# Layers' token products in paired units of 512 moving columns, another order of query blocks, and softmax biases by two scalar instructions

## The edit

**Pairs.** Two chunks of token units lie side by side: `raw_both`, `wh_both`, `wl_both` are [128, 2, 2048], and `raw[u]` and so on are views of them. A pair of units is two chunks, so 512 output columns. One token pass is now 12 matmuls of 512 moving columns, 256 from each chunk, and a unit of the pair covers two token blocks, not four. The first unit's passes handle token blocks 0 and 1, the second's 2 and 3. The second block of a unit starts half a pass behind the first (`PASS_STEPS`): pass 0 is the first four steps of block 0 (bank 0), pass 1 is two steps of block 1 and two of block 0, pass 2 the next such, pass 3 the last four steps of block 1. There are six pairs in a layer: keys, queries, values, z0, z1, and the first two output chunks.

**Quarters.** The weights of a pair are converted by quarters (512 columns of both chunks): ScalarE copies one (`next_quarter`), GpSimd subtracts it (`split_pair`). During the second unit of a token pair TensorE signals `quarter_used` as it is done with quarters 0 and 1; quarters 2 and 3 follow the pair's last pass. Convolution and query units, which keep the old shape, convert by halves (`half_high`). TensorE waits for `quarter_low`, `half_split`, and `w_ready`.

**Other parts.** Query blocks go 0, 3, 2, 1. The bias operation of a step is two operations of 128x1. Keys, values and gates are stored by token block with 512 contiguous columns, and their readers follow. The sums of the last norm share one start and stop flag between two token blocks.

```diff
+PAIR0, PAIRS, TURNED_PAIRS = L_CONV, 6, (0, 2)
+QUERY_BLOCKS = (0, 3, 2, 1)
+PASS_STEPS = (((0, (0, 1, 2, 3)),), ((1, (0, 1)), (0, (4, 5))), ((1, (2, 3)), (0, (6, 7))), ((1, (4, 5, 6, 7)),))
+QW = CW // 4
...
-    qb, h = TB - 1 - s // HEADS, s % HEADS
+    qb, h = QUERY_BLOCKS[s // HEADS], s % HEADS
...
+            def split_pair(n, separate):
+                for f in range(4):
+                    cols = slice(f * QW, f * QW + QW)
+                    pool.wait_ge(quarter_high[0], 4 * n + f + 1)
...
+                    last = nc.gpsimd.tensor_tensor(wl_both[:, :, cols], raw_both[:, :, cols],
+                                                   wh_both[:, :, cols].bitcast(F32), ALU.subtract)
+                    if f % 2 == 0:
+                        last.then_inc(quarter_low, 1)
+                    else:
+                        last.then_inc(half_split if f == 1 else w_ready, 2)
...
+                def next_quarter(unit, f):
+                    if f < 2:
+                        used = (unit - unit0 - PAIR0) // 2
+                        act.wait_ge(quarter_used, 2 * (4 * l + (0, None, 1, 2, 3)[used]) + f + 1)
+                    cols = slice(f * QW, f * QW + QW)
+                    for u in range(2):
+                        act.wait_ge(raw_landed[u], 16 * ((unit + 1) // 2) + 16)
+                    nc.scalar.activation(wh_both[:, :, cols], raw_both[:, :, cols], ACT.Copy
+                                         ).then_inc(quarter_high[0], 1)
...
+                        if p >= 2:
+                            empty(kind, j, p - 2)
+                        if j % 2:
+                            for f in ((), (0,), (1,), (2, 3))[p]:
+                                next_quarter(unit0 + PART0[kind] + j, f)
...
+                    for b, ks in PASS_STEPS[p]:
+                        if ks[0] == 0:
+                            pe.wait_ge(banks_free[(unit - 1) % 2], emptied(unit - 1, b))
+                        if u == 0 and b == 0:
+                            for f in range(ks[0] // 2, ks[-1] // 2 + 1):
+                                pair_ready(unit, f)
+                        last = token_steps(2 * u + b, b, ks)
+                        if ks[-1] == KT - 1:
+                            last.then_inc(tile_done, 1)
+                        elif u and b == 1:
+                            last.then_inc(quarter_used, 1)
+
+                def token_steps(tb, bank, ks):
+                    cols = slice(tb * P, tb * P + P)
+                    dst = ps[:, bank].rearrange("p (a c) -> p a c", a=2)
+                    for k in ks:
+                        w = slice(k * 256, k * 256 + 256)
+                        nc.tensor.matmul(dst, xh[:, k, cols], wh_both[:, :, w], start=(k == 0), stop=False)
...
-                    if s in (0, 2):
-                        u = s // 2
+                    if s in (0, HEADS):
+                        u = s // HEADS
...
-                    nc.vector.tensor_tensor(nbias[:, s % 2], smax[:, s % 2], nrq[:, qb, 2 * h:2 * h + 2], ALU.mult
-                                            ).then_inc(bias_ready, 1)
+                    for m in range(2):
+                        ins_ = nc.vector.tensor_scalar(nbias[:, s % 2, m:m + 1], smax[:, s % 2, m:m + 1],
+                                                       nrq[:, qb, 2 * h + m:2 * h + m + 1], None, ALU.mult)
+                        if m == 0:
+                            link(ins_)
+                    ins_.then_inc(bias_ready, 1)
```

More of the change, by code:

```diff
@@ L342, in build @@
         seam_tmp = sem("seam_tmp")
+        quarter_high = [sem(f"quarter_high{u}") for u in range(2)]
+        quarter_low = sem("quarter_low")
+        quarter_used = sem("quarter_used")
         tile_done = sem("tile_done")
@@ L699, in empty @@
                     last = (stage, j) == ("z", L_Z - 1)
-                    if t and not last:
+                    if t and stage == "conv" and j < 2:
                         take_high(unit + 2)
@@ L708, in empty, with half_high @@
                     else:
-                        dst = {"k": k_tok, "v": v, "z": zg}[stage][:, 2 * t:2 * t + 2, 256 * j:256 * j + 256]
-                        bank = bank.rearrange("p (b c) -> p b c", b=2)
+                        tb, c0 = 2 * (j % 2) + t, j // 2 * WIDTH
+                        dst = {"k": k_tok, "v": v, "z": zg}[stage][:, tb, c0:c0 + WIDTH]
+                    if t == 0 and stage in ("conv", "q") and unit >= unit0 + 2:
+                        half_high(unit + 2, t)
                     nc.scalar.activation(dst, bank, func).then_inc(banks_free[u], 1)
-                    if t and last:
-                        take_high(unit + 2)
+                    if t == 1 and stage in ("conv", "q") and unit >= unit0 + 2:
+                        half_high(unit + 2, t)
+                def half_high(chunk, half):
+                    u = chunk % 2
+                    cols = slice(2 * half * QW, 2 * half * QW + 2 * QW)
+                    act.wait_ge(raw_landed[u], 16 * (chunk // 2) + 16)
+                    nc.scalar.activation(wh[u][:, cols], raw[u][:, cols], ACT.Copy).then_inc(quarter_high[u], 2)
+                def next_quarter(unit, f):
[3 more added lines that the diff above has]
+                    cols = slice(f * QW, f * QW + QW)
+                    for u in range(2):
+                        act.wait_ge(raw_landed[u], 16 * ((unit + 1) // 2) + 16)
+                    nc.scalar.activation(wh_both[:, :, cols], raw_both[:, :, cols], ACT.Copy
+                                         ).then_inc(quarter_high[0], 1)
                 def mix_highs(j):
```

97 lines of the change are left out of this document (59 added, 38 removed).

## The computation

```python
h = rms_norm(x, norm_g[l]) * (1.0 + scale[:, None]) + shift[:, None]
gq, gk, gv, glr, gz, dq, dk, dv, dz = split_columns(h @ w_in[l])
gqkv = silu(causal_depthwise_conv(concatenate([gq, gk, gv]), conv_w[l]))
o_gla = gla_branch(gq, gk, gv, glr, gz, ...)    # gated linear attention, times silu(gz)
# diff_branch: 4 heads, 2 maps each, query blocks of 128, keys up to the query's chunk
s = einsum('bqhmd,bkhmd->bhmqk', q_block, k); s = where(mask, s, -inf)
p = softmax(s); attn = p[:, :, 0] - lam * p[:, :, 1]
o_diff = rms_norm(einsum('bhqk,bkhe->bqhe', attn, v), g_out) * (1.0 - lam_init) * silu(dz)
x = x + gate[:, None] * (concatenate([o_gla, o_diff]) @ w_out[l])
```

## The kernel as it stood

| | |
|---|---|
| median of 3 runs | 1777.86 us (1777.24 to 1780.52) |
| profiled execution | 1776.4 us |
| its span | 1774.6 us |
| mean granted TensorE clock | 0.996 of full speed |
| TensorE matmul (PE) busy | 1734.1 us, 98% of the span |
| TensorE weight load (PEld) busy | 1442.9 us, 81% |
| VectorE (DVE), ScalarE (ACT), GpSimd (POOL) busy | 756.3, 657.4, 736.3 us |

### One profiled run, no edit

The page is one execution under the profiler, slowest core; times in us unless marked ns, Lnnn a source line. Parts: engine busy times, 40 slices in busy tenths (PEclk is TensorE's granted clock), DMA queues, the critical chain, the costliest instruction groups (busy, mean ns, idle before and its releaser), DMA issues.

```text
span 1774.6 us, 23199 instructions
## 1 busy us (share of the span) xinstructions
PE 1734.1 (98%) x9109; PEld 1442.9 (81%) x9109; DVE 756.3 (43%) x900; ACT 657.4 (37%) x823; POOL 736.3 (41%) x315
## 2 busy tenths in 40 slices
PE   5999999999999999999999999999999999999997
PEld 2687898788898888888889888888888888888886
DVE  4646656576657433332332634541223433333222
ACT  4333663553564433333333322322223333333221
POOL 2233234243233444444444445444444444444442
PEclk9999999999999999999999999999999999999998
DMA  8542124222112322222223322222222232222321
GB/s 344 213 167 96 48 72 167 72 72 94 50 54 77 108 95 95 95 95 81 96 94 109 119 95 95 95 89 102 95 95 95 75 115 95 95 95 72 98 98 64
DMA packets 31728, 180.83 MB, mean 102 GB/s; under 512 B 4359, under 2 KB 6541, under 8 KB 15149
## 3 DMA queue, kind: packets, MB, share of 16 engines
q1 hardware_dynamic: 25456, 161.50, 25.8%
q10 hardware_dynamic: 6204, 18.39, 2.9%
HBM read 177.78 MB, written 2.10 MB: 101 GB/s over the span
## 4 chain that ended last, share of the span: by engine, by line
issue 53%; POOL 28%; PE 14%; DMA 2%; DVE 1%; ACT 1%; POOLq 1%; SPq 0%; DVEq 0%; ACTq 0%
POOL wl L538 28%; PE ps L981 2%; PE ps L983 2%; PE ps L982 2%; PE ps L1017 2%; DMA ada_w<-w_ada 1%; PE ps L1018 1%; PE ps L1019 1%; PE ps L1098 1%; PE ps L1235 1%; PE ps L1257 0%; POOLq L547 0%; DMA ada_late<-w_ada 0%; SPq L486 0%; PE ps L1268 0%
## 5 line engine op out<-in xcount | busy, mean ns | idle before, releaser
L538 POOL TENSOR_TENSOR wl<-raw,wh 128x1024 fp32r<-128x1024 f32 (+1 forms) x304 | 734.3, 2437 | 1009.8 <-ACT wh L586 1007.3
L981 PE MATMUL ps<-xh,wh 128*128 128x512 f32 x1280 | 503.2, 393 | 5.6 <-DVE xl L1726 2.4
L983 PE MATMUL ps<-xh,wl 128*128 128x512 f32 x1280 | 498.3, 389 | 0.0
L982 PE MATMUL ps<-xl,wh 128*128 128x512 f32 x1280 | 498.2, 389 | 0.0
L586 ACT ACTIVATE wh<-raw 128x2048 fp32r<-128x2048 f32 x151 | 289.2, 1915 | 550.0 <-PE ps L983 513.7
L981 PEld LDWEIGHTS ps<-xh,wh 128*128 128x128 f32 x1280 | 240.3, 188 | 64.9 <-issue 13.7
L983 PEld LDWEIGHTS ps<-xh,wl 128*128 128x128 f32 x1280 | 240.3, 188 | 50.8
L982 PEld LDWEIGHTS ps<-xl,wh 128*128 128x128 f32 x1280 | 240.4, 188 | 48.8 <-issue 0.5
L1017 PE MATMUL ps<-wh,xh 128*128 128x256 f32 x576 | 168.5, 293 | 0.0
L1019 PE MATMUL ps<-wl,xh 128*128 128x256 f32 x576 | 162.9, 283 | 0.0
L1018 PE MATMUL ps<-wh,xl 128*128 128x256 f32 x576 | 162.8, 283 | 0.0
(11 more groups left out here) (270 smaller groups left out, 1991.1 us busy)
## 6 DMA issues: line engine op xcount, KB each, us to landing
raw<-ffn_in_stream SPq DMA_DIRECT2D x44, 1024.0 KB, 4.8
raw<-mixer_stream SPq DMA_DIRECT2D x40, 1024.0 KB, 4.8
raw<-layer_stream SPq DMA_DIRECT2D x36, 1024.0 KB, 4.9
raw<-ffn_out_stream SPq DMA_DIRECT2D x32, 704.0 KB, 4.1
ada_late<-w_ada ACTq DMA_DIRECT2D x24, 512.0 KB, 4.6
ada_w<-w_ada SPq DMA_DIRECT2D x8, 1024.0 KB, 18.5
gate_w<-w_ada ACTq DMA_DIRECT2D x4, 1024.0 KB, 9.8
x<-x_t SPq DMA_DIRECT2D x1, 2048.0 KB, 7.6
```

The lines of the kernel that those rows point to most:

```text
L538: last = nc.gpsimd.tensor_tensor(wl[u][:, cols], raw[u][:, cols], wh[u][:, cols].bitcast(F32), ALU.subtract)
L981: nc.tensor.matmul(bank_ap, w0, x0, start=first, stop=False)
L982: nc.tensor.matmul(bank_ap, w0, x1, start=False, stop=False)
L983: return nc.tensor.matmul(bank_ap, w1, x0, start=False, stop=last)
```

## Expected

TensorE, busy 98% of the span, was taken as the bound. Terms summed to +2.6 us, with the clock's +1.4 to +4.0: 1776.4 profiled became 1780.4, plus 1.5 for the median 1781.9 us; range 1773 to 1786.

## Measured

About level: a run takes 0.25% more time than it did.

The changed kernel takes 1782.11 us (median of 14 runs, 1780.21 to 1783.80), the kernel before 1777.68 us (14 runs beside it): a ratio of 1.0025, 95% interval 1.0017 to 1.0033. The forecast was 1781.9 in 1773 to 1786, slower by over 0.2% the likeliest case; the change is clear of zero, and its interval reaches from just under 0.2% to 0.33%.

What follows compares the result with a forecast made beforehand.

Steps and rivals of the forecast that it cites:

- slower by over 0.2%: Whole kernel: clock falls once (1781.9 us) or twice (1783.3), or GpSimd's quarters are slower in two strips; chance 0.48.
- width, 64 passes: TensorE's token passes, both layers: 12 matmuls instead of 24 save 0.11 or 0.14 us a pass, -7.4 us.
- order of blocks and SiLU: End of attention: products move behind pass 51, gates' last SiLU ends 1.9 us earlier, waits go; -1.8 us, both layers.
- output handoffs, waits alone: After pass 55: TensorE waits for quarters of output weights, next chunk at T + 11.4, not T + 6.6; +9.6 us, both layers.
- keys of layer 1: Before layer 1's first key pass: weights ready at 380.6, TensorE there at 379.48; +1.1 us.
- queries of layer 1: Before layer 1's first query half: quarter 1 converts behind a bank copy, 4.1 us in all; +0.6 us.
- query squares: Query squares collide with the values' quarters, 0.25 us a layer; +0.5 us (0 to 1.5).
- clock: TensorE's clock falls behind an idle time at the output handoff, once in two layers; +1.4 us.
- biases, loads: Attention's two-part biases are covered on TensorE, 0; later loads of a pair's weights 0, up to +2 us.
- rival 1: Output handoffs stall but the clock stays: +2.6 us, 1780.5; with lower bounds -1.8, 1776.1; chance 0.36.
- no wait at 261: Sign on TensorE: the waits at 261.09 and 261.82, 0.4 and 0.6 us of delay, go.
- rival 3: Output handoff: second output tile doesn't wait for quarter 3, costs under 1 us; -5 us, 1772.9, at best 1768.7; chance 0.16.

Runs made afterwards that it cites:

- experiment 9: Kernel of experiment 8 with each 512-column matmul of a token pass issued as two of 256 columns: 1773.77 us.
- experiment 3: Changed kernel with the two idle times of each output handoff filled with 8 and 11 unread 512-column matmuls, every wait kept: 1779.18 us.
- experiment 4: Changed kernel with the biases of an attention step back as one 128x2 VectorE operation: 1782.25 us.
- experiment 1: Changed kernel with TensorE waiting at the output handoff only for the quarters its next products read: 1779.73 us, ratio to before 1.0013.
- experiment 5: Changed kernel with the output handoff reordered: first tiles of both chunks, then both second tiles, ScalarE and VectorE following: 1773.56 us, ratio to before 0.9969.
- experiment 8: Experiment 6 with gates' bank 0 activated before the root, root behind mix copies, last table reload dropped, last two transposes one step earlier: 1768.09 us, ratio to before 0.9944.
- experiment 7: Changed kernel with query blocks in order 1, 3, 2, 0 instead of 0, 3, 2, 1: 1783.68 us, ratio to before 1.0033.
- experiment 2: Changed kernel with each 512-column matmul of a token pass issued as two of 256 columns: 1786.62 us.
- experiment 6: Experiment 5 with low parts of two pairs made chunk by chunk and quarters 1 and 2 converted ahead of bank copies: 1772.01 us, ratio to before 0.9964.

## Looking back

### Why the prediction was right, step by step

| step | forecast | shown |
|---|---|---|
| width, 64 passes | -7.4 | -7.1 to -7.4 (experiment 9; 0.11 to 0.12 a pass) |
| order of blocks and SiLU | -1.8 | -2.0 (from pass 34 to the end of pass 55 3.44 less in each layer, the passes themselves 2.44 of it) |
| output handoffs, waits alone | +9.6 | +9.2 (2 x 4.6, experiments 3 and 4) |
| keys of layer 1 | +1.1 | +1.1 |
| queries of layer 1 | +0.6 | +0.8 |
| query squares | +0.5 | +1.0 (1.19 instead of 0.21 us, layer 0 alone; +0.1 in experiment 3's execution) |
| clock | +1.4 | +1.5 for each fall behind the second wait, 0 for one between the waits |
| biases, loads | 0 | 0 |

Without the clock the right column adds up to +2.7, the left to +2.6; the small errors cancel: squares and queries came dearer, the handoffs cheaper and the gain of order and SiLU larger than forecast.

**Width.** Right, and shown by itself. The four rows of starts were enough; the durations of matmuls would have said 283 ns against 390.

**The handoff.** Forecast: TensorE at T + 1.8 and T + 7.9, T the end of pass 55. In the trace T is 268.4 and the starts are 270.43 and 276.00, T + 2.0 and T + 7.6. The second came earlier because GpSimd's two quarters took 5.41 us and not 5.8. Both are forced by the queue on ScalarE and by two subtractions in a row, as the working had it; experiments 1, 5 and 8 take these apart and the time follows. The next chunk was forecast at T + 11.4 and stands at T + 11.2 in experiment 4, T + 12.8 with the fall. One sum is off: from T + 6.5 the working's own terms give a lower bound of +3.45 us a layer, not 3.7, so the low case of rival 1 is 1775.6.

**Order and SiLU.** The size is right, the parts are not shown: experiment 7 gives the order of blocks 0.2 us a layer, and no run takes the other 0.8 apart.

**Clock.** The waits and passes alone were forecast at +2.6 us. The profile of experiment 4, in which the lower clock cost nothing, shows +2.7 in the layers (534.0 - 531.3); the profile of the change, with two falls behind second waits, +5.9. The medians' +4.4 lies between them. I took one fall as the likeliest, and had no term for where it lands: the profiles show two that cost (the change, 7), one (1 and 2) and, in experiment 4, two that the second wait hides. How often a costly fall comes stays open: no run counted it, and the 2.9 us that filling gave back can hold up to 0.9 of the squares' wait. That 1781.9 met 1782.11 so closely is partly luck, since the start of the program, which I took for constant, differs by about 2 us between executions.

**Attention and biases.** Nothing idle inside attention, no wait at 261, as said; two biases are 2 x 0.21, not 2 x 0.15 us, and it doesn't matter.

**Where my reasons failed.** Not in the forecast but in the first experiment: of the waits behind a wait I named the low parts of the mix and missed `o_diff`, though the earlier trace rows had shown VectorE's multiplications going from 2.87 to 6.90 us beside GpSimd. What the order of blocks is worth I had put into idle time at the last products; experiment 7 shows that in the changed kernel it acts through the squares, the root and quarter 1. And rival 3 set its point where the work behind T is under 2.7 us; the way that was open is another, not less work behind T but other products for TensorE meanwhile.

### What to carry to other kernels

When two buffers become one, count what the next stage needs before its first and its second product, and who still owns it: the wider matmul won 7 us and the joint buffer cost 12. Often the order of the products can be chosen so that only the part that is ready is read, and each wait is for the part that the next instruction reads; both came before any faster operation, and together with ScalarE's queue (table loads, bank copies) put in order of need, and the low parts of two pairs made chunk by chunk, they gave 14 us. In experiment 4 a lower clock cost nothing, because TensorE then waited for GpSimd anyway: look at where a fall lands before you price it. After removing a wait, look at what is late next, and above all at a VectorE chain that runs while GpSimd does.

### What the runs showed of the hardware

- Matmuls of fp32 parts with 128 stationary columns start 0.12 us apart at 256 moving columns and 0.228 at 512, so 24 of the one cost 0.06 to 0.14 us more than 12 of the other, 0.11 on average.
- With two idle times of TensorE of 2.03 and 2.56 us, 3.0 us of work between them, the granted clock fell behind the second in the profile of the change (0.59) and behind the first in that of experiment 4 (0.69, with a first idle time of 2.02); behind 1.6 and 2.6 us it fell in one layer of experiment 2 and not in the other. Useless matmuls in the gaps kept it at 1.00 in both layers (experiment 3), and the median was 2.9 us lower.
- A fall of the clock ahead of a wait for another engine cost nothing (experiment 4: 12 products took 1.5 us longer, the wait was 1.5 us shorter); behind the wait it cost 1.5 us.
- A 128x1 multiplication by a scalar from memory took 212 to 216 ns in all 64 cases of the changed kernel, 24 of which overlap a GpSimd operation; the 128x2 product of two tensors took 160 ns to 1.84 us.
- The first SiLU behind a root brings a table load of 1.28 us: a dummy one in the changed kernel (264.85), the gates' own in experiments 5, 6 and 8, where copies had run between root and SiLU without one.
